# Splitting projection weights one slot later in a token mixer and mixture-of-experts step

## The chip, the cores and the metric

The kernel runs on one core of a Trainium2 chip. The metric is the device time of one launch in microseconds (us); lower is better. The engines are named as in the profile: PE is TensorE's matmuls and PEld its weight loads, DVE is VectorE, ACT is ScalarE, POOL is GpSimd, SP is SyncE, which issues the loads.

## The reference, cut to what matters

One layer over 1024 prompt rows, 16 meta rows and 64 sample rows: RMSNorm, one wide projection, two linear-attention branches (retention and GLA), a gated merge, an output projection, a second RMSNorm, and a routed mixture of experts.

```python
h = rmsnorm(x, g_mix)
proj = h @ w_in       # ret_q, ret_k, ret_v, ret_g, gla_q, gla_k, gla_v, gla_g, lowrank, z_ret, z_gla
merged = sigmoid(z_ret) * (retention(...) @ w_br_ret) + sigmoid(z_gla) * (gla(...) @ w_br_gla)
x = x + merged @ w_out
x = x + hier_moe(rmsnorm(x, g_ffn), ...)      # 32 experts, two for each token
y = rmsnorm(x, g_final)
```

Everything is float32. A product A @ B is made of three passes of a faster matmul format: each operand is split into a high part (the value rounded to that format) and a low part (the value less its high part), and high x high, high x low and low x high are added up in PSUM. So each block of weights must be split before TensorE can use it.

## The kernel before, in words

**Stages.** The 1152 rows (9 tiles of 128) are worked off by the mixer in three passes of three tiles each; the code calls such a pass `s`, and this text a super. Behind the third super the routing follows, then the experts, which stream all expert weights. The change touches the mixer alone.

**Blocks of weights.** A super reads 19 blocks (`NB`), each cut into 3 pieces (the last has 2): blocks 0 to 7 are the projection, blocks 8 to 15 hold the z and branch weights of one output slice each, and blocks 16 to 18 are the output projection. SP loads a block into one of three buffers `stage`, as soon as the block three before it has been used. ScalarE makes the high part of each piece (`split_hi`, the ACTIVATE of L548, into one of two buffers `wh`), and VectorE the low part (`split_lo`, the TENSOR_TENSOR of L826, into `wl`, which lies in the place of `stage`). TensorE waits for the low parts of all pieces of a block before its first matmul with it (`pe.wait_ge(w_lo, split(b))` in `project`, L1077, and in `z_part`, L1249).

**The item loop.** Within a super every engine runs its own list of instructions in program order, and all of these lists are written along the same counter `i` from 0 to 28. At `i` below 24 TensorE does `project(s, i)`, 24 matmuls of one item: block `i // 3`, tile `i % 3`. So item 3w is the first that needs block w. At `i` of 24 to 27 it does `z_part`: block 8 at 24 and 25, block 9 at 26 and 27. Behind that, within the same `i`, it does small matmuls and transposes of earlier items (`outputs`, `updates`, `scores`, `qk_transposes`, `o_transposes`, gates, and from the second super on the router's work of the super before). Groups of three items alternate: `i % 6` of 0 to 2 are "a" items (queries and keys) and of 3 to 5 are "b" items (values and gates).

ScalarE at `i` first takes item `i` out of PSUM (`evac_a`, `evac_b`, waiting for `project(s, i)`), then the statistics (`squares`), the transposed queries and keys (`qkT_evac`), the scaling of an earlier output (`og_scale`), its transposed form (`oT_evac`, L627), and, from the second super on, sums for the second norm (`x2_sum`). VectorE at `i` does rotary or key scaling, the states, `gated`, `mask`, `oT_low` (L949) and, at `i` of 1 to 3 from the second super on, `norm2` (L838). **The last thing at each `i`, on either engine, is one piece of a weight split**: this text calls it the slot `i`.

**Which piece stands in which slot.** One generator runs over blocks 1 to 9, 27 pieces in order. Its first piece is taken ahead of the loop (ahead of the first super, or at the end of the super before), and then slot `i` takes piece `i + 1`, with two at `i == 24`. So the last piece of block w is split in slot 3w - 2, and block 9 is complete in slot 24. Blocks 10 to 18 and block 0 of the next super are split elsewhere, by code that the change leaves as it is.

Of the kernel before, what the change touches and what calls it, by code (L numbers as in the profile page):

```python
# [181 lines left out]
def build(nc, x_all, states, consts, list_init, g_mix, g_ffn, g_final, g_gla, wmix, gk2, w_router, b_router, wexp,  # L182
# [5 lines left out]
    with ExitStack() as ctx:  # L188
# [336 lines left out]
        def _(act):  # L525
# [14 lines left out]
            def split_hi(b):  # L540

                if b >= SUPER * NB:
                    return
                for q, (c, n) in enumerate(pieces_of(b % NB)):
                    act.wait_ge(w_in[b % 3][q], arrived(b, q))
                    if q == 0 and b >= 2:
                        act.wait_ge(*done(b - 2))
                    act.activation(whi_[b % 2][:, c:c + n], stage[b % 3][:, c:c + n], ACT.Copy).then_inc(w_hi, 1)  # L548
                    yield

            def split_ahead_hi(s):
                for w in range(1, B_Z + 2):
                    yield from split_hi(s * NB + w)

            def x2_sum(j, s):
                act.wait_ge(x2_add, s * 3 * TPS + 2 * TPS + j + 1)
                act.wait_ge(n2_sum, s * TPS + j)
# [80 lines left out]
            rms_sum(2, 0)  # L638
            hT_evac(1, 0)
            hT_evac(2, 0)  # L640
            splits = split_ahead_hi(0)
            next(splits)
            for s in range(SUPER):
                c0 = tok0(s)
                for i in range(ITEMS + 5):
                    if a_unit(i) is not None:
                        evac_a(s, i)
                    if b_unit(i) is not None:
                        evac_b(s, i)
                    if b_unit(i - 2) is not None and b_unit(i - 2) >= RET_U:  # L650
                        squares(s, b_unit(i - 2))
                    if a_unit(i - 1) is not None:
                        qkT_evac(s, a_unit(i - 1), i)
                    if b_unit(i - 3) is not None:
                        og_scale(s, b_unit(i - 3))
                    if b_unit(i - 4) is not None:
                        oT_evac(s, b_unit(i - 4))
                    if i == 3:
                        act.wait_ge(glr_tr, (s + 1) * TPS)
                        act.activation(glrT[0:RANK, :], ps[0:RANK, B_G, 0:TOK], ACT.Copy).then_inc(glr_cp, 1)  # L660
                    if i == 4:
                        act.wait_ge(gate_mm, s * 2 + 1)
                        act.activation(la[:, 0:2, :].rearrange("p t n -> p (t n)"), ps[:, B_G, :], ACT.Copy)\
                           .then_inc(gate_cp, 1)
                    if i == 5:
                        act.wait_ge(gate_mm, s * 2 + 2)
                        act.activation(la[:, 2, :], ps[:, B_G, 0:256], ACT.Copy).then_inc(gate_cp, 1)
                    if i == 6:

                        act.wait_ge(gate_cp, s * 2 + 2)  # L670
                        laf, gaf = (x[:, :, :].rearrange("p t n -> p (t n)") for x in (la, ga))
                        act.activation(gaf, laf, ACT.Abs).then_inc(gate_l, 1)
                        act.wait_ge(gate_l, s * 3 + 1)
                        act.activation(gaf, gaf, ACT.Exp, scale=-1.0).then_inc(gate_l, 1)
                        act.wait_ge(gate_l, s * 3 + 2)
                        act.activation(gaf, gaf, ACT.Ln, bias=1.0).then_inc(gate_l, 1)
                    if i == 7:
                        act.wait_ge(dec_mm, s * 2 + 1)
                        act.activation(edec[:, 0:2, :].rearrange("p t n -> p (t n)"), ps[:, B_G, :], ACT.Exp)\
                           .then_inc(dec_e, 1)  # L680
                    if i == 8:
                        act.wait_ge(dec_mm, s * 2 + 2)
                        act.activation(edec[:, 2, :], ps[:, B_G, 0:256], ACT.Exp).then_inc(dec_e, 1)
                        act.activation(aT[:, :, :].rearrange("p h c -> p (h c)"),
                                       ps[:, B_G, 256:256 + RET_P * 2 * TPS], ACT.Exp).then_inc(dec_e, 1)
                    if s and i < TPS:
                        x2_sum(i, s - 1)
                    if s and 4 <= i < 4 + 3 * TPS:
                        t, x = (s - 1) * TPS + (i - 4) // 3, (i - 4) % 3
                        if x < 2:  # L690
                            h2T_evac(2 * t + x)
                        else:
                            lt_evac(t)
                    next(splits, None)
                    if i == ITEMS:
                        next(splits, None)

                for d in range(DC):
                    act.wait_ge(m_part, s * DC + d)
                    act.wait_ge(zr_mm, s * 2 * DC + 2 * d + 1)  # L700
                    act.activation(sz[:, 0, c0:], ps[:, z_banks(d)[0][0], c0:TOK], ACT.Sigmoid)
                    act.wait_ge(zr_mm, s * 2 * DC + 2 * d + 2)
                    act.activation(sz[:, 1, c0:], ps[:, z_banks(d)[0][1], c0:TOK], ACT.Sigmoid).then_inc(z_sig, 1)
                    for _ in split_hi(s * NB + B_Z + d + 2):
                        pass
                    act.wait_ge(m_sum, s * DC + d + 1)
                    act.activation(mT[0][:, d, c0:], mz[:, 2, c0:], ACT.Copy).then_inc(mT_hi, 1)
                    if s < SUPER - 1 and 3 <= d < 3 + TPS:
                        rms_sum(d - 3, s + 1)

                more = s < SUPER - 1
                if more:
                    hT_evac(0, s + 1)
                    hT_evac(1, s + 1)
                for _ in split_hi(s * NB + B_OUT + 2):
                    pass
                if more:
                    hT_evac(2, s + 1)
                    for _ in split_hi((s + 1) * NB):
                        pass  # L720
                    splits = split_ahead_hi(s + 1)
                    next(splits)
            s = SUPER - 1
            for j in range(TPS):
                x2_sum(j, s)
# [73 lines left out]
        def _(vec):  # L799
# [20 lines left out]
            def split_lo(b):  # L820
# [3 lines left out]
                for q, (c, n) in enumerate(pieces_of(w)):  # L824
# [1 line left out]
                    vec.tensor_tensor(wlo_[b % 3][:, c:c + n], stage[b % 3][:, c:c + n],  # L826
                                      whi_[b % 2][:, c:c + n].bitcast(F32), ALU.subtract).then_inc(w_lo, 1)
                    yield

            def split_ahead_lo(s):  # L830
                for w in range(1, B_Z + 2):
                    yield from split_lo(s * NB + w)

            def norm2(j, s):
                t = s * TPS + j
# [154 lines left out]
            vec.tensor_scalar(gffn[:], gffn[:], float(D) ** 0.5, None, ALU.mult).then_inc(g_scaled, 1)  # L990
            vec.wait_ge(g_scaled, 3)
            vec.wait_ge(cst_in, 16)
            splits = split_ahead_lo(0)
            next(splits)
            for s in range(SUPER):
                for i in range(ITEMS + 5):
                    if a_unit(i) is not None:
                        if i // 6 < RET_P:
                            rotary(s, i)
                        else:  # L1000
                            gla_keys(s, i)
                    if b_unit(i - 1) is not None and b_unit(i - 1) >= RET_U:
                        state(s, b_unit(i - 1))
                    if b_unit(i - 2) is not None:
                        gated(s, b_unit(i - 2), i)
                    if b_unit(i - 1) is not None and b_unit(i - 1) < RET_U:
                        state(s, b_unit(i - 1))
                    if b_unit(i) is not None and b_unit(i) < RET_U:
                        mask(s, b_unit(i))
                    if b_unit(i - 4) is not None:  # L1010
                        oT_low(s, b_unit(i - 4))
                    if i == 6:
                        laf, gaf = (x[:, :, :].rearrange("p t n -> p (t n)") for x in (la, ga))
                        vec.wait_ge(gate_l, s * 3 + 3)
                        vec.wait_ge(vec_step, mark(vec.tensor_scalar(laf, laf, 0.0, None, ALU.min)))
                        vec.wait_ge(vec_step, mark(vec.tensor_tensor(laf, laf, gaf, ALU.subtract)))
                        vec.tensor_scalar(laf, laf, 1.0 / 16.0, None, ALU.mult).then_inc(gate_la, 1)
                    if s and 1 <= i <= TPS:
                        norm2(i - 1, s - 1)
                    if s and i in ROWS_AT:  # L1020
                        logits_out((s - 1) * TPS + ROWS_AT.index(i))
                    next(splits, None)
                    if i == ITEMS:
                        next(splits, None)

                for d in range(DC):
# [20 lines left out]
                    pass  # L1047
                x2_part(s, 2, 1)
                x2_part(s, 2, 2)
                if more:  # L1050
                    splits = split_ahead_lo(s + 1)
                    next(splits)
            s = SUPER - 1
            for j in range(TPS):
                norm2(j, s)
# [885 lines left out]
```

## Time and profile before

| what | value |
|---|---|
| median of 3 runs | 1565.41 us (1561.64 to 1569.31) |
| the profiled execution's own time | 1561.64 us |
| its span, first to last instruction | 1559.9 us |
| around the span | 1.7 us |
| PE, PEld, DVE, ACT, POOL busy, share of the span | 90%, 76%, 61%, 52%, 21% |
| mean granted clock of TensorE | 0.963 |

The mixer reaches from the start to about 850 us, the routing to about 905 us, and the experts from there to some 1518 us. A granted clock of 1.00 is 2.4 GHz and of 0.50 is 1.2 GHz. Matmuls are pipelined, so the durations in rows overlap: a matmul of 384 columns shows 0.34 us, but the next starts 0.17 us later.

### The profile page before, as it was taken

The numbers are of one execution on the slowest core, as the hardware profiler recorded it, in microseconds if no ns is written. First come the engines' busy times: TensorE is split into PE (matmuls) and PEld (weight loads), VectorE is DVE, ScalarE is ACT, GpSimd is POOL, SyncE is SP. The second block draws the span as 40 slices with busy tenths as digits, with TensorE's granted clock in tenths as the row PEclk, the third lists the DMA queues.
The fourth block names the chain that finished last, engine by engine and source line by source line (L and its number), as shares of the span: only waits on it lengthen the run. The fifth ranks groups of instructions, "written<-read, shape, count | busy, mean of one in ns | idle before, by whom it ended". The sixth has DMA issues, their size and how long they took to land. (4 is left out here: it accounts for less than half of the span.)

```text
span 1559.9 us, 22524 instructions
## 1 busy us (share of the span) xinstructions
PE 1399.2 (90%) x7902; PEld 1189.7 (76%) x7902; DVE 957.6 (61%) x1120; ACT 812.3 (52%) x1093; POOL 323.5 (21%) x344
## 2 busy tenths in 40 slices
PE   5999999999999999999995059999999999999980
PEld 5899999999999999999994047667676666666650
DVE  5544554554445455444443258998888888888853
ACT  4544442453444345344322147776777776777742
POOL 1111120111112111111110412332323222133213
PEclk9999999999999999999998569999999999999995
DMA  6424333533333353233322389999999999999956
GB/s 252 158 82 168 123 127 116 194 120 112 132 122 122 110 203 122 82 121 122 122 75 81 122 290 382 375 375 373 374 375 377 380 378 379 372 377 377 379 158 253
DMA packets 71319, 349.57 MB, mean 224 GB/s; under 512 B 10657, under 2 KB 11058, under 8 KB 46402
## 3 DMA queue, kind: packets, MB, share of 16 engines
q1 hardware_dynamic: 60130, 318.64, 53.6%
q0 software_dynamic: 9824, 25.28, 7.0%
q10 hardware_dynamic: 1296, 4.72, 0.7%
q8 instruction: 45, 0.74, 0.2%
q14 instruction: 24, 0.20, 0.0%
HBM read 321.31 MB, written 27.75 MB: 224 GB/s over the span
## 5 line engine op out<-in xcount | busy, mean ns | idle before, releaser
L1384 DVE TENSOR_TENSOR wlo<-est,whi 128x2048 fp32r<-128x2048 f32 x193 | 440.1, 2289 | 113.9 <-ACT whi L1380 86.1
L1380 ACT ACTIVATE whi<-est 128x2048 fp32r<-128x2048 f32 x193 | 368.5, 1916 | 148.1 <-DMA est<-wexp 94.1
L826 DVE TENSOR_TENSOR wl<-stage,wh 128x1024 fp32r<-128x1024 f32 (+1 forms) x168 | 219.6, 1335 | 56.5 <-ACT wh L548 55.2
L1739 PE MATMUL ps<-whi,xT 128*96 128x512 f32 x512 | 205.8, 402 | 19.7 <-DVE xT L1689 19.6
L548 ACT ACTIVATE wh<-stage 128x1024 fp32r<-128x1024 f32 (+1 forms) x168 | 172.5, 1059 | 94.9 <-PE ps L1065 91.2
L1741 PE MATMUL ps<-whi,xT 128*96 128x512 f32 x512 | 203.9, 398 | 0.0
L1740 PE MATMUL ps<-wlo,xT 128*96 128x512 f32 x512 | 202.8, 396 | 0.0
L1063 PE MATMUL ps<-wh,hT 128*128 128x384 f32 (+1 forms) x576 | 200.7, 348 | 1.3 <-DVE wl L826 1.3
L1065 PE MATMUL ps<-wh,hT 128*128 128x384 f32 (+1 forms) x576 | 194.2, 337 | 0.0
L1064 PE MATMUL ps<-wl,hT 128*128 128x384 f32 (+1 forms) x576 | 194.1, 337 | 0.0
L1063 PE MATMUL ps<-hT,wh 128*128 128x384 f32 (+1 forms) x384 | 127.8, 333 | 4.5 <-DVE wl L826 4.5
L1739 PEld LDWEIGHTS ps<-whi,xT 128*96 128x96 f32 x512 | 83.7, 163 | 57.4 <-issue 17.4
L1065 PE MATMUL ps<-hT,wl 128*128 128x384 f32 (+1 forms) x384 | 126.4, 329 | 0.0
L1064 PE MATMUL ps<-hT,wh 128*128 128x384 f32 (+1 forms) x384 | 126.3, 329 | 0.0
L1063 PEld LDWEIGHTS ps<-wh,hT 128*128 128x128 f32 x576 | 108.6, 188 | 6.4 <-issue 3.3
L1741 PEld LDWEIGHTS ps<-whi,xT 128*96 128x96 f32 x512 | 83.6, 163 | 36.4 <-issue 0.3
L1740 PEld LDWEIGHTS ps<-wlo,xT 128*96 128x96 f32 x512 | 83.9, 164 | 34.6 <-issue 0.2
L1739 PE MATMUL ps<-whi,hidT 128*96 128x512 f32 x256 | 104.1, 407 | 5.2 <-DVE hidT L1718 5.2
L1064 PEld LDWEIGHTS ps<-wl,hT 128*128 128x128 f32 x576 | 108.7, 189 | 0.0
L1065 PEld LDWEIGHTS ps<-wh,hT 128*128 128x128 f32 x576 | 108.6, 189 | 0.0
L1741 PE MATMUL ps<-whi,hidT 128*96 128x512 f32 x256 | 101.8, 398 | 0.0
L1740 PE MATMUL ps<-wlo,hidT 128*96 128x512 f32 x256 | 101.5, 397 | 0.0
(229 smaller groups left out, 2275.6 us busy)
## 6 DMA issues: line engine op xcount, KB each, us to landing
est<-wexp SPq DMA_DIRECT2D x193, 1024.0 KB, 12.6
stage<-wmix SPq DMA_DIRECT2D x165, 512.0 KB, 4.7
H<-x_all SPq DMA_DIRECT2D x9, 512.0 KB, 8.0
XR<-x_all SPq DMA_DIRECT2D x9, 512.0 KB, 8.0
x_scratch<-XR SPq DMA_DIRECT2D x9, 512.0 KB, 8.6
h_scratch<-H SPq DMA_DIRECT2D x9, 512.0 KB, 2.8
cx<-x_scratch SPq DMA_DIRECT2D x9, 512.0 KB, 7.8
y_all<-co ACTq DMA_DIRECT2D x9, 512.0 KB, 6.7
```

Of the source, the lines that this page charges most:

```text
L548: act.activation(whi_[b % 2][:, c:c + n], stage[b % 3][:, c:c + n], ACT.Copy).then_inc(w_hi, 1)
L826: vec.tensor_tensor(wlo_[b % 3][:, c:c + n], stage[b % 3][:, c:c + n], whi_[b % 2][:, c:c + n].bitcast(F32), ALU.subtract).then_inc(w_lo, 1)
L1063: pe.matmul(out, A[0][ka], B[0][kb], start=start, stop=False)
L1064: pe.matmul(out, A[0][ka], B[1][kb], start=False, stop=False)
L1065: return pe.matmul(out, A[1][ka], B[0][kb], start=False, stop=stop)
L1380: act.activation(whi[q][:], est[q][:], ACT.Copy).then_inc(e_hi[q], 1)
L1384: vec.tensor_tensor(wlo[q][:], est[q][:], whi[q][:].bitcast(F32), ALU.subtract).then_inc(e_lo[q], 1)
L1739: pe.matmul(out, A[0][ka], B[0][kb], start=start, stop=False)
L1740: pe.matmul(out, A[0][ka], B[1][kb], start=False, stop=False)
L1741: return pe.matmul(out, A[1][ka], B[0][kb], start=False, stop=stop)
```

## The change

The generator over blocks 1 to 9 is gone, and with it the piece taken ahead of the loop. Instead slot `i` splits piece `i % 3` of block `i // 3 + 1`; slot 24 splits pieces 0 and 1 of block 9, and slot 25 piece 2. The same is done on ScalarE and VectorE. So the last piece of block w, for w from 1 to 8, moves from slot 3w - 2 to slot 3w - 1, and that of block 9 from slot 24 to slot 25. The work is the same, and TensorE's, POOL's and SP's code is untouched.

```diff
-            def split_ahead_hi(s):
-                for w in range(1, B_Z + 2):
-                    yield from split_hi(s * NB + w)
-
...
-            splits = split_ahead_hi(0)
-            next(splits)
             for s in range(SUPER):
                 c0 = tok0(s)
+                splits = iter(())
                 for i in range(ITEMS + 5):
+                    if i < ITEMS and i % 3 == 0:
+                        splits = split_hi(s * NB + i // 3 + 1)
+                    elif i == ITEMS:
+                        splits = split_hi(s * NB + B_Z + 1)
                     if a_unit(i) is not None:
                         evac_a(s, i)
...
                     next(splits, None)
-                    if i == ITEMS:
+                    if i >= ITEMS:
                         next(splits, None)
...
                     for _ in split_hi((s + 1) * NB):
                         pass
-                    splits = split_ahead_hi(s + 1)
-                    next(splits)
```

VectorE's list has the same edits, with `split_lo` for `split_hi`. `ITEMS` is 24 and `B_Z` is 8.

## Rows read from the trace of the kernel before

**Rows 1.** Who TensorE waited for: total us, times, longest us.
```profile
PE ps L1739 <- DVE xT L1689: 19.6, 20, 3.3
...
PE ps L1063 <- DVE wl L826: 5.8, 5, 1.7
```

**Rows 2.** Windows: two supers, experts: length, PE, PEld, DVE, ACT, POOL busy, PEclk, DMA, GB/s.
```profile
17.00:280.00 263.00, 257.61 (x1686) 246.65 (x1685) 133.37 (x219) 113.82 (x230) 35.88 (x54) 1.00 0.37 136
280.00:556.00 276.00, 272.89 (x1726) 261.95 (x1725) 135.37 (x215) 120.13 (x239) 42.38 (x56) 1.00 0.36 130
...
930.00:1500.00 570.00, 550.28 (x2565) 387.54 (x2564) 494.92 (x334) 410.97 (x333) 160.86 (x119) 0.99 1.01 374
```

**Rows 3.** Timeline, second super, around item 18: start, duration, engine, line, operation.
```profile
382.16 1.23 DVE L826 TENSOR_TENSOR wl<-stage,wh 128x1024 fp32r<-128x1024 f32 x1 [0.39 <-ACT wh L548]
...
385.88 0.44 PE L1063 MATMUL ps<-wh,hT 128*128 128x384 f32 x1
...
386.33 1.08 ACT L548 ACTIVATE wh<-stage 128x1024 fp32r<-128x1024 f32 x1
...
387.44 1.23 DVE L826 TENSOR_TENSOR wl<-stage,wh 128x1024 fp32r<-128x1024 f32 x1 [0.33 <-ACT wh L548]
```

**Rows 4.** Timeline, second super, start of item 6.
```profile
313.09 0.42 PE L1063 MATMUL ps<-wh,hT 128*128 128x384 f32 x1
...
314.95 1.23 DVE L826 TENSOR_TENSOR wl<-stage,wh 128x1024 fp32r<-128x1024 f32 x1 [0.60 <-ACT wh L548]
```

**Rows 5.** Timeline, first super, start of item 12.
```profile
90.48 0.44 PE L1063 MATMUL ps<-wh,hT 128*128 128x384 f32 x1
...
92.69 1.22 DVE L826 TENSOR_TENSOR wl<-stage,wh 128x1024 fp32r<-128x1024 f32 x1
```

**Rows 6.** Timeline, second super, start of item 21.
```profile
400.42 0.42 PE L1063 MATMUL ps<-wh,hT 128*128 128x384 f32 x1
...
401.51 0.37 ACT L627 ACTIVATE oT<-ps 128x256 fp32r<-128x256 f32 x1
...
402.87 1.23 DVE L826 TENSOR_TENSOR wl<-stage,wh 128x1024 fp32r<-128x1024 f32 x1 [0.52 <-ACT wh L548]
```

**Rows 7.** Timeline, second super, start of item 3.
```profile
294.36 0.45 PE L1063 MATMUL ps<-wh,hT 128*128 128x384 f32 x1 [0.65 <-DVE wl L826]
...
296.99 1.28 DVE L838 SCALAR_TENSOR_TENSOR H<-XR,rn,gffn 128x1024 f32<-128x1024 f32 x1 [1.50 <-POOL rn L743]
...
298.19 1.22 DVE L826 TENSOR_TENSOR wl<-stage,wh 128x1024 fp32r<-128x1024 f32 x1
```

**Rows 8.** Timeline, second super, start of the z matmuls of block 9.
```profile
424.60 0.42 PE L1063 MATMUL ps<-hT,wh 128*128 128x384 f32 x1
...
425.64 0.38 ACT L627 ACTIVATE oT<-ps 128x256 fp32r<-128x256 f32 x1
```

**Rows 9.** Windows around waits of TensorE; columns as in rows 2.
```profile
172.00:180.00 8.00, 6.33 (x41) 6.05 (x41) 7.82 (x9) 6.62 (x10) 2.94 (x3) 1.00 0.90 322
...
924.50:927.80 3.30, 0.55 (x4) 0.36 (x4) 3.30 (x3) 3.30 (x5) 0.06 (x1) 1.00 1.02 412
927.90:934.60 6.70, 5.59 (x13) 3.72 (x14) 5.92 (x6) 2.21 (x3) 0.95 (x1) 0.50 1.03 378
...
1054.20:1057.50 3.30, 3.30 (x9) 2.10 (x8) 2.98 (x3) 0.76 (x2) 0.10 (x1) 0.50 1.03 367
...
1511.60:1514.90 3.30, 3.15 (x8) 2.13 (x9) 0.10 (x1) 0.00 (x0) 1.44 (x1) 0.50 0.40 32
```

**Rows 10.** TensorE's timeline: the matmul that ended each of four waits.
```profile
176.77 0.42 PE L1063 MATMUL ps<-hT,wh 128*128 128x336 f32 x1 [1.67 <-DVE wl L826]
...
929.01 0.74 PE L1739 MATMUL ps<-whi,xT 128*96 128x512 f32 x1 [2.58 <-DVE xT L1689]
...
1053.18 0.88 PE L1750 MATMUL ps<-cst,gX 96*128 96x96 f32 x8 [1.68 <-DMA gX<-h_scratch,tix]
...
1511.75 0.74 PE L1739 MATMUL ps<-whi,hidT 128*96 128x512 f32 x1 [5.17 <-DVE hidT L1718]
```

More of the change, by code:

```diff
@@ L828, in split_lo @@
                     yield
-            def split_ahead_lo(s):
-                for w in range(1, B_Z + 2):
-                    yield from split_lo(s * NB + w)
             def norm2(j, s):
@@ L992, in _ @@
             vec.wait_ge(cst_in, 16)
-            splits = split_ahead_lo(0)
-            next(splits)
             for s in range(SUPER):
+                splits = iter(())
                 for i in range(ITEMS + 5):
+                    if i < ITEMS and i % 3 == 0:
+                        splits = split_lo(s * NB + i // 3 + 1)
+                    elif i == ITEMS:
+                        splits = split_lo(s * NB + B_Z + 1)
                     if a_unit(i) is not None:
@@ L1022, in _ @@
                     next(splits, None)
-                    if i == ITEMS:
+                    if i >= ITEMS:
                         next(splits, None)
@@ L1049, in _ @@
                 x2_part(s, 2, 2)
-                if more:
-                    splits = split_ahead_lo(s + 1)
-                    next(splits)
             s = SUPER - 1
```

## The prediction, made before the changed kernel ran

> **What bounds the kernel now.** I read the views in this order. First the windows by stage: in the mixer TensorE is busy 257.6 of 263 us and 272.9 of 276 us at a granted clock of 1.00, while VectorE and ScalarE are busy for about half of either stretch or less; in the experts the DMA engines are full (share 1.01) [rows 2]. So before 830 us the end is set by TensorE's own work and by whatever makes it wait, and a microsecond of wait there is a microsecond of the kernel. Then the waits: TensorE waits 5.8 us in all for low parts of mixer weights, in 5 waits, none over 1.7 us [rows 1]. The split is thus hidden today, and the question is by how much. That is read from the timeline, at the start of each item that is the first of a block.
>
> **The cover today.** Item 18 of the second super needs block 6. Its last piece was done by VectorE in slot 16, at 382.16 + 1.23 = 383.39, and TensorE started the item at 385.88 [rows 3], so the cover is 2.5 us. Slot 17, the next one, is where the changed kernel does that last piece. In the trace slot 17 holds the first piece of block 7, of the same size and with the same two instructions, so its end shows when the last piece of block 6 would be ready: 387.44 + 1.23 = 388.67, which is 2.8 us behind the start of item 18 [rows 3]. The slot cannot come sooner: it is last in its `i` on two engines that work in order. ScalarE first takes item 17 out of PSUM, which starts when TensorE has finished that item's matmuls, and TensorE has only short matmuls left before it wants the block.
>
> **The change part by part.** No instruction is added or removed. Each of the 27 blocks (9 in each of 3 supers) is complete one slot later, and TensorE waits at the head of its queue for it. Behind that wait stand all 24 matmuls of the item and the small matmuls of that `i`; ScalarE's evacuations wait for these, and VectorE and POOL for ScalarE's. Nothing slips past, so each shortfall moves all later work of the mixer, and by the next block three items later both engines have caught up: they wait for TensorE again. I add the shortfalls up. Five kinds of place repeat:
>
> - Last item of kind b, ScalarE free as soon as TensorE is: 388.67 - 385.88 = 2.79 us [rows 3]. Blocks 6 and 8 in all supers and 1, 2, 3 in the first: 9 places, 2.78 to 2.87 each, 9 x 2.8 = 25.2 us.
> - Second and third super, blocks 2, 3 and 4, with router work in the same `i`: 314.95 + 1.23 - 313.09 = 3.1 us [rows 4]; 6 places, 18.6 us. Block 4 of the first super is apart: 92.69 + 1.22 - 90.48 = 3.4 us [rows 5].
> - Blocks 5 and 7, whose last item is of kind a, with `og_scale` and `oT_evac` ahead of the split: 402.87 + 1.23 - 400.42 = 3.7 us [rows 6]; 6 places, 22.2 us.
> - Block 1 in the second and third super, where the slot on VectorE stands behind a `norm2` that itself waits for POOL: 298.19 + 1.22 - 294.36 = 5.05 us [rows 7]; 2 places, 10.1 us. TensorE already waits 0.65 us there.
> - Block 9, slot 25, which is empty today. From the start of `oT_evac` to the end of the low part took 402.87 + 1.23 - 401.51 = 2.6 us in kind a [rows 6]; from the `oT_evac` of slot 25 that gives 425.64 + 2.6 = 428.2, against a start at 424.60, 3.6 us [rows 8]; 3 places, 10.8 us.
>
> The sum is 25.2 + 18.6 + 3.4 + 22.2 + 10.1 + 10.8 = 90.3 us. From the end of a low part to the matmul that waited for it the trace shows 0.06 us (293.08 + 1.22 to 294.36), so 27 more of these give 1.6: **92 us**. Bounds: if each start is 0.3 us earlier or later than read, 84 to 100.
>
> What costs nothing: one piece fewer is split between supers and one more inside the loop. It leaves ScalarE's and VectorE's lists at a place where TensorE works on the block before, and both are idle for about half of the super [rows 2]. The loads are issued three blocks ahead on conditions of TensorE that don't change in order, so they arrive earlier against their use than today. If that cover were gone, one late piece would cost 1.06 + 1.23 us.
>
> A wait in one place could be filled if TensorE took other work first. The Trainium skill (TensorE: Matmul & The Clock Gate, Part 2) says that only weight loads are pulled ahead there and that matmuls stay in program order; by that the wait is a full one, and if matmuls could pass each other the 92 us would shrink towards 0. The trace is of one mind with the first: after the 0.65 us wait nothing of that `i` had run ahead [rows 7].
>
> **The clock.** The waits have a second price. Four waits of TensorE bear on it [rows 10]. After one of 1.67 us at 176.77 the clock stayed at 1.00 [rows 9]. Around one of 2.58 us ending at 929.01, with little matmul work ahead of it, it stood at 0.50 from 927.9 to 934.6; after one of 1.68 us and some small transposes it stood at 0.50 from 1054.2 to 1057.5; and at the end of one of 5.17 us from 1511.6 to 1514.9 [rows 9]. The work lost in these stretches is half the time in which TensorE worked in them: 5.6/2 = 2.8, 3.3/2 = 1.7 and 3.15/2 = 1.6 us, 2.0 on average. All 27 waits here would be 2.8 us or longer, each in the midst of dense matmuls, with a few small ones just ahead. They are nearer to 2.58 and 5.17 than to 1.67, so I let nine in ten be followed by such a fall: 27 x 0.9 x 2.0 = **49 us**. Bounds: none falls, 0; each costs the dearest 2.8, 76 us.
>
> The Trainium skill (same page, section on HAM oscillation) pictures waits of 3 to 5 us between bursts of matmuls as what brings the engine to half rate each time. By it the nine waits of 2.8 us would be spared.
>
> **The sum.** The profiled execution took 1561.6 us (span 1559.9, 1.7 around it), which is 3.8 under the median of 1565.4. 1561.6 + 92 + 49 = 1702.6; on the scale of the median 1706.
>
> **The rivals.**
> - *The waits come, and the clock holds.* For it: the wait of 1.67 us that left it at 1.00, and TensorE is far busier between the waits than in the routing. Against: the other three. 1565 + 92 = 1657.
> - *Only the 18 longer waits, of 3.1 us and up, bring it down.* 18 x 2.0 = 36 us in place of 49: 1565 + 92 + 36 = 1693. For it: in dense matmuls the trace has one wait that left the clock alone (1.67 us) and one that brought it down (5.17 us), and 2.8 lies between. Against it: the fall around the wait of 2.58 us. The Trainium skill's section named above describes this case.
> - *The low stretches last longer*, as the 6.7 us one did, because the half clock leaves too little work done in them, or waits fall into them: 27 x 2.8 = 76 us, 1733.
> - *The other side: no change.* The later piece is hidden all the same. Place: between the end of an item's matmuls and the next item. TensorE's small matmuls there would have to cover ScalarE's and VectorE's turn. They would have to last 2.8 us longer than they do; it decides only if a slot's end falls ahead of the item's start, and it does so at none of the places shown. Then 1565. A gain has no place: all that the mixer could win back is the 5.8 us of waits for `wl` [rows 1], 1560 at best, which is inside what counts as no change.
>
> **How the numbers follow.** Waits with a fall at most of them 0.50 (own range 1690 to 1722); only the longer ones 0.15; clock holds 0.14; longer stretches 0.17; no change 0.03; a gain 0.01. The likeliest is 1706. The range goes from 1650, the clock holding and the waits at the low end of their bound, to 1740; it leaves out something like 1.5 in 10. A measurement of this kernel can tell some 0.5% (8 us) from no change; slower by over that 0.96, within 0.03, faster 0.01.
>
> **What would show it.** TensorE's waits for the low part of mixer weights go from 5 waits and 5.8 us to 27 more and about 98 us, five-odd kinds by length as above, the longest 5.7 us at item 3 of the second and third super. VectorE's low part ends 0.06 us before each such item starts. The granted clock over the mixer falls from 1.00 to about 0.93 to 0.95, in stretches at 0.50 that follow the waits. Each super from the second on grows by some 47 us; the experts' stretch stays. The prediction is wrong in its main step if the waits are not 27 or much shorter than 2.8 us, and in its second if the clock stays at 1.00 or falls for longer than a few microseconds each time.

## The result and the profile after

| | before | changed |
|---|---|---|
| median, us | 1567.36 (4 runs, 1561.64 to 1569.57) | 1703.87 (4 runs, 1698.47 to 1706.71) |
| ratio, 95% interval | | 1.0877 [1.0852, 1.0902] |
| profiled execution: span, mean clock | 1559.9, 0.963 | 1707.5, 0.926 |

The kernel became 8.8% slower, 137 us by the ratio; 1706 was predicted. The profiled execution took 1709.3 us, somewhat above the timed ones.

The stretches that answer to [rows 2], here the first super's time again, then nearly all of the mixer, and then most of the experts:

```profile
17.00:280.00 263.00, 229.40 (x1371) 217.45 (x1372) 110.01 (x188) 98.59 (x209) 33.99 (x52) 0.92 0.31 113
...
17.00:850.00 833.00, 736.13 (x4398) 699.69 (x4399) 340.98 (x577) 306.16 (x641) 99.81 (x152) 0.92 0.30 109
...
1090.00:1650.00 560.00, 541.63 (x2540) 380.66 (x2539) 488.87 (x331) 405.44 (x329) 148.95 (x117) 1.00 1.01 373
```

TensorE now idles for 97 of 833 us, and its granted clock is 0.92 in place of 1.00. The experts are as they were. All of the loss lies in the mixer: its last products with the router weights ended at 847.0 us before and end at 995.2 us now. That is 148.2 us, as much as the spans differ (147.6).

TensorE's waits, which answer to [rows 1]:

```profile
PE ps L1056 <- DVE wl L823: 92.6, 30, 5.8
...
PE ps L1732 <- DVE xT L1682: 23.0, 25, 3.3
```

L1056 and L823 are the lines that were L1063 and L826. Five waits and 5.8 us for low parts became 30 and 92.6: 27 at the first item of blocks 1 to 9 of the three supers, and the three of 1.4 to 1.7 us for block 10 that were there before. The other two of before, of 0.65 us at item 3, are now part of longer ones. One place of each kind, in the order of [rows 3] to [rows 8]:

```profile
463.59 1.08 ACT L548 ACTIVATE wh<-stage 128x1024 fp32r<-128x1024 f32 x1
...
464.69 1.23 DVE L823 TENSOR_TENSOR wl<-stage,wh 128x1024 fp32r<-128x1024 f32 x1 [0.33 <-ACT wh L548]
...
465.97 0.69 PE L1056 MATMUL ps<-wh,hT 128*128 128x384 f32 x1 [2.77 <-DVE wl L823]
...
372.12 0.69 PE L1056 MATMUL ps<-wh,hT 128*128 128x384 f32 x1 [2.89 <-DVE wl L823]
...
108.19 0.69 PE L1056 MATMUL ps<-wh,hT 128*128 128x384 f32 x1 [3.41 <-DVE wl L823]
...
446.05 1.23 DVE L823 TENSOR_TENSOR wl<-stage,wh 128x1024 fp32r<-128x1024 f32 x1 [0.52 <-ACT wh L548]
447.33 0.44 PE L1056 MATMUL ps<-wh,hT 128*128 128x384 f32 x1 [3.47 <-DVE wl L823]
...
347.72 0.69 PE L1056 MATMUL ps<-wh,hT 128*128 128x384 f32 x1 [5.76 <-DVE wl L823]
...
520.69 0.69 PE L1056 MATMUL ps<-hT,wh 128*128 128x384 f32 x1 [3.43 <-DVE wl L823]
```

Predicted were 2.8, 3.1, 3.4, 3.7, 5.7 (5.05 and the old 0.65) and 3.6 us. In each place the matmul starts 0.05 us behind the end of VectorE's low part (464.69 + 1.23 to 465.97). The rows also tell of the second price: a first matmul that lasts 0.69 us, where 0.44 is the rule, runs at the half clock. A stretch around two such waits, with normal items between the low stretches, and one longer low stretch:

```profile
421.00:424.90 3.90, 1.01 (x7) 0.77 (x6) 3.07 (x9) 1.54 (x2) 0.88 (x2) 1.00 0.88 351
425.00:428.30 3.30, 3.30 (x12) 3.30 (x11) 0.00 (x0) 0.00 (x0) 0.00 (x0) 0.50 0.02 7
428.40:448.80 20.40, 16.93 (x110) 15.77 (x110) 8.46 (x22) 7.22 (x20) 1.77 (x4) 1.00 0.20 73
448.90:452.20 3.30, 3.30 (x12) 3.30 (x11) 0.00 (x0) 0.00 (x0) 0.00 (x0) 0.50 0.08 30
503.50:510.20 6.70, 5.78 (x18) 5.79 (x19) 0.86 (x1) 0.00 (x0) 0.00 (x0) 0.50 0.47 171
```

The PEclk column (third from the right) falls to 0.50 for 3.4 us, or for 6.8 us as from 503.5. The first row holds a wait that ended at 424.3; here the fall follows it. In 16 of the 25 places with a fall it came sooner, before the wait had ended, as at 503.5 in a wait that ended at 504.4; in the other 9 it came up to 1.5 us behind the end.

### The profile page after: what moved, and what is told of

It is laid out like the page before. It is cut to its first block and busy times, and to the rows that moved or that the text cites. A ratio compares the mean times of both kernels' runs of the same rounds, so it can differ in the third digit from the quotient of the medians.

```text
span 1707.5 us, 22524 instructions
## 1 busy us (share of the span) xinstructions
PE 1460.1 (86%) x7902; PEld 1243.2 (73%) x7902; DVE 958.5 (56%) x1120; ACT 811.5 (48%) x1093; POOL 313.1 (18%) x344
## 5 line engine op out<-in xcount | busy, mean ns | idle before, releaser
L1056 PE MATMUL ps<-wh,hT 128*128 128x384 f32 (+1 forms) x576 | 218.9, 380 | 69.5 <-DVE wl L823 69.5
L823 DVE TENSOR_TENSOR wl<-stage,wh 128x1024 fp32r<-128x1024 f32 (+1 forms) x168 | 219.6, 1334 | 56.9 <-ACT wh L548 55.6
L1057 PE MATMUL ps<-wl,hT 128*128 128x384 f32 (+1 forms) x576 | 210.4, 365 | 0.0
L1058 PE MATMUL ps<-wh,hT 128*128 128x384 f32 (+1 forms) x576 | 210.0, 364 | 0.0
L1056 PEld LDWEIGHTS ps<-wh,hT 128*128 128x128 f32 x576 | 121.6, 211 | 78.2 <-DVE wl L823 74.7
L1056 PE MATMUL ps<-hT,wh 128*128 128x384 f32 (+1 forms) x384 | 132.7, 346 | 23.1 <-DVE wl L823 23.1
L1057 PE MATMUL ps<-hT,wh 128*128 128x384 f32 (+1 forms) x384 | 130.6, 340 | 0.0
L1058 PE MATMUL ps<-hT,wl 128*128 128x384 f32 (+1 forms) x384 | 130.5, 340 | 0.0
L1057 PEld LDWEIGHTS ps<-wl,hT 128*128 128x128 f32 x576 | 122.0, 212 | 0.0
L1058 PEld LDWEIGHTS ps<-wh,hT 128*128 128x128 f32 x576 | 121.0, 210 | 0.0
L1598 POOL DMA_INDIRECT x_scratch<-yS,pix x32 | 74.8, 2338 | 165.7 <-DVE yS L1690 165.7
```

The costliest lines, as they stand in the source:

```text
L1056: pe.matmul(out, A[0][ka], B[0][kb], start=start, stop=False)
L1057: pe.matmul(out, A[0][ka], B[1][kb], start=False, stop=False)
L1058: return pe.matmul(out, A[1][ka], B[0][kb], start=False, stop=stop)
L1598: pool.indirect_dma_start(out=x2_dram, out_offset=bass.IndirectOffsetOnAxis(ap=pix[:, 1:2], axis=0), in_=yS[:], in_offset=None, compute_op ...
```

## The experiments

The theory: each of the 27 late pieces makes TensorE wait for as long as its slot ends behind the old start of the item, some 92 us in all, and the waits bring the clock down, some 45 us more. All runs are compared with the kernel before on the same chip.

### Let TensorE wait for the next slot, and move nothing

```diff
 # the kernel before, project() and z_part(); w is 1 to 7, d is 0
-                    pe.wait_ge(w_lo, split(b))
+                    pe.wait_ge(w_lo, split(b) + (1 if w else 0))
...
-                    pe.wait_ge(w_lo, split(b))
+                    pe.wait_ge(w_lo, split(b) + (1 if d == 0 else 0))
```

> The kernel before, all splits in their old slots; only TensorE's wait at the first item of blocks 1 to 8 asks for one more low part, the first piece of the next block, which stands in slot 3w - 1. Block 9 is left alone. Theory (the slot's lateness is the whole cost): 24 waits of the lengths of the changed kernel, 92 - 11 = 81 us, and 24/27 of a clock price of some 48 us = 43 us: about 1690 us (1680 to 1700). Rival (moving the split work itself disturbs other work): most of the cost is missing, under 1650.

Measured: 1688.2 us, ratio 1.0784 [1.0753, 1.0814], 121 us above before (124 expected). Its waits:

```profile
PE ps L1063 <- DVE wl L826: 82.3, 27, 5.8
```

No piece has moved, and the time is that of the changed kernel less block 9 (three places, 16 us with their clock). So the cost lies in the moment at which TensorE may go on, and the work of splitting disturbs nothing that shows by standing elsewhere.

### Fill the waits with matmuls

```diff
 # the changed kernel; project(), the bank's own waits now stand ahead of it. z_part() alike
+            def filler(bank, n):
+                for f in range(n):
+                    pe.matmul(ps[:, bank, 0:TOK], hT[0][:, f % DC, 0:P], hT[0][:, f % DC, 0:TOK], start=True, stop=True)
...
                 if j == 0:
+                    if w:
+                        filler((i + 1) % 2, n)     # n of 14 to 18, 30 at block 1 of supers 2 and 3
                     pe.wait_ge(w_lo, split(b))
```

> The changed kernel with 14 to 18 more matmuls (30 at block 1 of the second and third super) of 384 columns ahead of each of the 27 waits, into the PSUM bank that the item is about to overwrite, sized to fill most of the wait at 0.17 us each. Their result is discarded by the item's first matmul. Theory (two prices, lateness and clock): starts stay as late as they are, the granted clock of the mixer goes back to 1.00, and the time is that of before plus 92, about 1658 us (1650 to 1668). Rival (the whole 137 us are lateness, and the clock costs nothing): 1700 or more.

Measured: 1660.2 us, ratio 1.0595 [1.0571, 1.0619], 93 us above before. The windows and the waits:

```profile
17.00:850.00 833.00, 814.72 (x5119) 774.18 (x5120) 364.82 (x603) 325.87 (x669) 108.08 (x156) 1.00 0.32 117
```

```profile
PE ps L1056 <- DVE wl L823: 10.5, 19, 1.8
```

With 456 more matmuls the kernel is 44 us faster than the changed one. The blocks start as late as in the changed kernel, since VectorE's list is the same, but the clock stays at 1.00 over the whole stretch. This splits the loss: **93 us for lateness (92 predicted) and 44 us for the clock (49 predicted)**, each known to some 4 or 5 us by the intervals of the ratios. The additional matmuls did not make the starts later: in both traces the distance from the item ahead to the first item of a late block grew by the same amounts, 91.4 us over the 27 places in the changed kernel and 91.5 here.

### Fill a part of each wait

The same with `n` of 6 at all 27 places.

> As the filled waits, but 6 more matmuls (1.0 us) at each of the 27 places, so that waits of 1.7 to 2.5 us (two of 4.7) are left. If only waits of about 2.8 us and more bring the clock down, nearly all falls go and the time is 1660 to 1668 us. If shorter ones do too, part of the falls stays: 1670 to 1695.

Measured: 1676.5 us, ratio 1.0699 [1.0682, 1.0717]. The waits left were these, some 58 us without those for block 10, and the clock of the mixer 0.98:

```profile
PE ps L1056 <- DVE wl L823: 62.9, 30, 4.7
```

```profile
17.00:850.00 833.00, 764.50 (x4740) 723.94 (x4741) 357.86 (x596) 321.13 (x662) 106.28 (x155) 0.98 0.32 115
```

In this trace 10 of the 27 waits come with a fall, against 25 of 27 in the changed kernel's. So shorter waits come with a fall less often, but those of about 2 us still do now and then.

### ScalarE's high parts early, VectorE's low parts late

ScalarE's list is that of the kernel before, VectorE's that of the changed one; no other line differs.

> ScalarE's list of the kernel before (high parts one slot earlier) with VectorE's list of the changed kernel. Theory (VectorE's slot is late by itself, because it too is last in its turn): only the 0.3 to 0.6 us in which VectorE waited for the high part in the slot is won back, up to 2 us at block 3 of the later supers, some 13 us with a little clock: 1685 to 1695 us. Rival (ScalarE's lateness is the cost and VectorE follows in free time): under 1620 us.

Measured: 1683.2 us, ratio 1.0727 [1.0696, 1.0758], 21 us less than the changed kernel.

```profile
PE ps L1059 <- DVE wl L826: 77.6, 30, 5.8
```

This is also 2 us below the range I gave. 15 us of the waits are gone, for the most part those in which VectorE itself waited for the high part (13 expected). The rest is VectorE's own lateness. Having one of the two engines ahead buys little, since the second is last in its turn too.

### Only blocks 2, 4, 6 and 8 late

```diff
 # the kernel before; pieces taken at slot i
+            def slot(i):
+                return 0 if i in (2, 8, 14, 20) else 2 if i in (5, 11, 17, 23, 24) else int(i < 24)
...
-                    next(splits, None)
-                    if i == ITEMS:
-                        next(splits, None)
+                    for _ in range(slot(i)):
+                        next(splits, None)
```

> The kernel before with the last piece moved one slot later for blocks 2, 4, 6 and 8 alone, 12 places, of 2.8 to 3.4 us by the timeline of before: lateness 36 us in all. Theory (places add up one by one, each with its clock price of 1.7 to 2.0 us): 1567 + 36 + 22 = 1625 us (1617 to 1632). Rival (the late places feed each other, so that half of them cost less than half of 137): under 1610 us. Rival (these shortest waits spare the clock): 1603.

Measured: 1621.2 us, ratio 1.0343 [1.0321, 1.0364], 54 us above before (58 expected). Waits for low parts rose to these, of which 34.3 us are new; all but one of the 12 new waits last 2.8 or 2.9 us, and 10 of the 12 came with a fall:

```profile
PE ps L1067 <- DVE wl L828: 40.1, 17, 3.4
```

Twelve places cost 4.5 us each, all 27 cost 5.1 each with the longer kinds among them. The places add up, and the short ones don't spare the clock.

### The same slot, but first in its turn

```diff
 # the changed kernel, ScalarE; VectorE alike, behind rotary() or gla_keys()
                     if b_unit(i) is not None:
                         evac_b(s, i)
+                    next(splits, None)
+                    if i >= ITEMS:
+                        next(splits, None)
...
-                    next(splits, None)
-                    if i >= ITEMS:
-                        next(splits, None)
```

> The changed kernel, same piece in the same slot number, but the slot stands at the head of the turn: right behind ScalarE's evacuation of item i and right behind VectorE's rotary or key scaling, ahead of all other work of that i. Theory (the wait is the time from the end of the item's matmuls to the end of the slot, so work ahead of the slot counts): by the rows of before the lateness falls to some 1.9 us at 9 places, 2.3 at 7, 2.7 at 6, 2.4 at 2, none for block 9, 54 us in all, with 25 to 40 of clock: 1645 to 1662 us. Rival (only the number of the slot counts): about 1704 us.

Measured: 1627.0 us, ratio 1.0388 [1.0367, 1.0409], 61 us above before. That is far below the 1704 of the rival, but also below the range I gave.

```profile
PE ps L1056 <- DVE wl L823: 44.5, 25, 2.8
```

40 us of these are new where I had expected 54. The timeline shows where I was off, first at item 18 of the second super and then at item 9:

```profile
417.52 1.06 ACT L548 ACTIVATE wh<-stage 128x1024 fp32r<-128x1024 f32 x1
...
418.62 1.23 DVE L823 TENSOR_TENSOR wl<-stage,wh 128x1024 fp32r<-128x1024 f32 x1 [2.90 <-ACT wh L548]
...
419.90 0.69 PE L1056 MATMUL ps<-wh,hT 128*128 128x384 f32 x1 [2.25 <-DVE wl L823]
```

```profile
359.61 1.05 ACT L548 ACTIVATE wh<-stage 128x1024 fp32r<-128x1024 f32 x1
...
360.94 1.22 DVE L823 TENSOR_TENSOR wl<-stage,wh 128x1024 fp32r<-128x1024 f32 x1
...
362.22 0.44 PE L1056 MATMUL ps<-wh,hT 128*128 128x384 f32 x1 [0.22 <-DVE wl L823]
```

At blocks 6 and 8 a wait of 2.25 us is left (1.9 expected). At blocks 2 to 4 of the later supers it is 0.6 us or less (2.3 expected), which makes up most of the 14 us. TensorE has router work there in the same `i`; that the split now runs in its cover fits, but no run tests it, and the same blocks of the first super, which has no router work, also waited only 0.5 to 1.1 us (1.9 to 2.3 expected). The clock cost less too: the profiled execution, which was 6 us faster than the median, has 6 falls. The direction holds: what counts is what stands ahead of the slot, and not its number. The sum was off by 14 us of waits and a like share of clock.

### Further ahead than before

The kernel before with two pieces ahead of the loop instead of one, so that slot `i` takes piece `i + 2`.

> The kernel before with the generator one more piece ahead: two pieces taken ahead of the loop, slot i takes piece i + 2, one piece in slot 24. The first piece of block w + 1 now falls in slot 3w - 2, where ScalarE must wait for item 3w - 1 to be multiplied before it may overwrite the buffer. Theory (what counts is the cover at each block's start, and it was already positive): only the two waits of 0.65 us can be won, and ScalarE's blocked turn costs nothing as long as its evacuations are done in time: 1560 to 1570 us, no change that can be measured. Rival (a lead has a price of its own, ScalarE blocked for an item): 1575 us or more.

Measured: 1566.3 us, ratio 0.9997 [0.9983, 1.0011]: no change. The waits of 0.65 us are gone:

```profile
PE ps L1063 <- DVE wl L826: 4.5, 3, 1.7
```

So more cover than needed brings nothing that these runs can measure (their interval reaches 3 us down), and ScalarE's blocked turn costs nothing that they can measure either.

### A version faster than both

The three waits left are for block 10. They stem from a wait that is coarser than it need be: its first two pieces overwrite the part of the buffer `wh` that only block 8's z matmuls read, but `split_hi` waits for its branch matmuls too.

```diff
 # on top of two pieces ahead; split_hi
-                    if q == 0 and b >= 2:
+                    if b % NB == B_Z + 2 and q < 2:
+                        act.wait_ge(zr_mm, b // NB * 2 * DC + 2)
+                    elif b >= 2 and (q == 0 or b % NB == B_Z + 2):
                         act.wait_ge(*done(b - 2))
...
 # VectorE, loop over d
+                    lows = split_lo(s * NB + B_Z + d + 2)
+                    if d == 0:
+                        next(lows)
+                        next(lows)
                     m_parts(s, d)
-                    for _ in split_lo(s * NB + B_Z + d + 2):
+                    for _ in lows:
```

> The kernel with two pieces ahead, and in addition the first two pieces of block 10 are split as soon as the z matmuls of block 8, which used that buffer's first two thirds, are done, in place of after its branch matmuls too; VectorE makes their low parts ahead of the first gated sums. The waits for block 10 (1.67, 1.40 and 1.40 us in the trace of before) should go, with the two of 0.65 us: by the theory that each microsecond of wait at a block's start is one of the kernel, 1567 less 5 to 6 us, a ratio of 0.996 to 0.998. Rival (the wait comes back at the branch matmuls of the next slice, which need the gated sums that are now later): 1.000.

Measured: 1560.3 us, ratio 0.9961 [0.9947, 0.9975], 6 us (0.4%, with an interval of 4 to 8 us) faster than the kernel before. No wait for low parts is left in the list of waits. The timeline has two pieces ahead of the gated sums (L959, L960) and one behind them:

```profile
438.83 2.36 DVE L828 TENSOR_TENSOR wl<-stage,wh 128x1024 fp32r<-128x1024 f32 x2 [2.71 <-ACT wh L550]
...
441.11 0.54 DVE L959 TENSOR_TENSOR mz<-sz,ps 128x384 f32<-128x384 f32 x1
441.57 0.55 DVE L960 TENSOR_TENSOR mz<-sz,ps 128x384 f32<-128x384 f32 x1
...
442.03 1.22 DVE L828 TENSOR_TENSOR wl<-stage,wh 128x1024 fp32r<-128x1024 f32 x1
```

The 5.8 us of waits in [rows 1] were all that stood between the kernel before and full cover, and the gain agrees with them. From item 3 of the second super to item 3 of the third, which holds waits of 1.40 and 0.65 us before, the distance went from 276.5 to 273.9 us.

## Why the prediction was right

**The bound.** As read: TensorE sets the mixer's end, and all of the loss is its loss. The experts didn't change.

**The cover and the 27 places.** Right, in number and in kind. The lengths differ from the predicted ones by 0 to 0.3 us. Summed as waits they are 86.8 us (92.6 less 4.5 for block 10 and 1.3 that was there), 5 below the 92 of the sum. The prediction had counted from start to start, though, and a wait in a row begins only at the modelled end of the matmul ahead, when the next could have started already. Counted from start to start they are 91.4 us, and the filled run gives 93 in the time of the kernel.

**Nothing slips past.** Right. The starts of item 3 of the second and third super lie at 347.72 and 673.54 now and lay at 294.36 [rows 7] and 570.83 before; in the filled run they lie at 331.55 and 639.55. The third super's before and after, then both of the filled run:

```profile
570.83 0.45 PE L1063 MATMUL ps<-wh,hT 128*128 128x384 f32 x1 [0.65 <-DVE wl L826]
```

```profile
673.54 0.69 PE L1056 MATMUL ps<-wh,hT 128*128 128x384 f32 x1 [5.77 <-DVE wl L823]
```

```profile
331.55 0.44 PE L1056 MATMUL ps<-wh,hT 128*128 128x384 f32 x1 [0.52 <-DVE wl L823]
...
639.55 0.44 PE L1056 MATMUL ps<-wh,hT 128*128 128x384 f32 x1 [0.53 <-DVE wl L823]
```

The distance went from 276.5 to 325.8 us, by 49 where 47 were predicted. The Trainium skill (TensorE: Matmul & The Clock Gate, Part 2) states that matmuls stay in program order. The traces agree: none of the small matmuls behind a wait ran in it, and the 456 matmuls put ahead of the waits took the place of idle time alone.

**The clock.** The mechanism was right, and the size as far as the runs can tell. By the medians the clock cost 44 us, some 5 either way, where 49 were predicted. The traces show the price of one fall: between the two item starts above, the filled run took 308.0 us and the changed kernel 325.8, and nine falls bear on this stretch, which makes 17.8/9 or 2.0 us each, as assumed. The trace of the changed kernel has 25 falls over the three supers where 24 were assumed, but it is of the longest execution (1709.3 us at a clock of 0.926, the others at 0.927 to 0.935), so the others will have had fewer; its mixer clock of 0.92 also lies just under the 0.93 to 0.95 that I had named. Two things I had not seen. Most falls came in the wait and not behind it. And the last 22 us of the mixer have falls of their own, here three of 3.4 us from 977.9 on, which belong to no late block: the run with two pieces ahead has one of 6.8 us there too. The first of the three, and then that one:

```profile
977.90:981.30 3.40, 2.71 (x14) 2.34 (x14) 1.13 (x1) 0.60 (x1) 0.00 (x0) 0.50 0.83 329
```

```profile
832.80:839.50 6.70, 5.06 (x22) 3.75 (x23) 1.63 (x2) 1.36 (x3) 0.94 (x2) 0.50 0.60 240
```

They are a part of why this execution lost 148 us and not 137. That the average of three unlike falls of the experts' stage (1.6 to 2.8 us) gave the right price is in part luck.

**The rivals.** "The clock holds" (1657) is not what happened, but it is what the filled run came to when the clock was held up by other matmuls, 1660. "Only the 18 longer waits": refuted by the trace of the changed kernel, where 7 of the 9 waits of this shortest kind come with a fall, and by the run with the even blocks. "Longer low stretches" (1733): 12 of the 25 did last 6.8 us, but not all, and the price of one was 2.0 us and not 2.8. "No change" fell with the first item 3.

**The sum.** 93 for 92 and 44 for 49: the total of 137 against a predicted 141 does not rest on large errors that cancel.

## What to carry to other kernels

Work done for another engine is free only up to the start of its use: measure that cover, in the timeline, as the end of the last piece against the start of its first user, and compare it with what one slot later would give; the next slot's row is there to be read. A wait in dense matmuls costs more than its length, here some 2 us more whenever TensorE's clock fell with it, which it did in most waits of 2.5 us and up. The next slot's row tells the new time only if the work keeps its place in the engine's turn: where it was put first in the turn, the same kind of reading was off by 14 of 54 us. Where the waits can't be avoided, matmuls of no use in them are cheaper than idling, and once cover is there, more of it buys nothing.

## What the runs showed of the hardware

How often a wait of TensorE amid the mixer's matmuls comes with a fall of the granted clock to half, in the wait or up to 1.5 us behind its end, counted over the ten traces of this case (waits of over 0.9 us, behind the start of the first item and ahead of the last 22 us of the mixer):

| wait, us | waits | with a fall |
|---|---|---|
| 0.9 to 1.8 | 77 | 0 |
| 1.8 to 2.2 | 10 | 6 |
| 2.2 to 2.5 | 27 | 11 |
| 2.5 to 3.0 | 57 | 46 |
| over 3.0 | 27 | 27 |

There is no sharp limit, and the length of the wait is not all that counts. With ScalarE's high parts early, one more fall, at 380.5, came at the end of a wait of only 0.86 us; ahead of that wait TensorE had done small matmuls and transposes alone for some 3 us. The Trainium skill (TensorE: Matmul & The Clock Gate, section on HAM oscillation) pictures waits of 3 to 5 us as what brings the engine back to half rate; above 3 us the traces agree without exception, and they put four out of five waits of 2.5 to 3.0 us beside them. The low stretches counted here lasted 3.4 or 6.8 us. I had not expected that waits of 2 us would do it at times and not at others, at the same place of the program and with the same work around them: with the split first in its turn, the wait of 2.25 us at item 18 had no fall in the first super and one in each of the others. What decides it stays open.
